# Turned query weights and contexts kept in another column order, and the first function table loaded at the start

**Trace summary.** One profiled execution on the slowest core, in us unless ns is written; L12 is line 12 of the kernel. 1 busy time (PEld: TensorE's weight loads), 2 busy tenths in 40 slices (PEclk: granted clock), 3 DMA queues, 4 the chain that ended last, 5 costly groups with the idle time before them and its releaser, 6 DMA issues.

```text
span 569.0 us, 6441 instructions; the slowest of 8 cores (547.9 to 569.0 us)
## 1 busy us (share of the span) xinstructions
PE 515.8 (91%) x2668; PEld 300.8 (53%) x2668; DVE 116.7 (21%) x185; ACT 141.2 (25%) x211; POOL 11.1 (2%) x12
## 2 busy tenths in 40 slices
PE   2999897999999799999999998999999989777674
PEld 1757562564555455577577776677767833111111
DVE  2342625501100151313011016201000010001012
ACT  3431525011200132324232224325312310001002
POOL 0000000520000000000000000000000000000000
PEclk9988887888888899999999999999999999999998
DMA  8799786696988999986997989999999999999991
GB/s 244 246 272 340 250 293 194 200 292 200 305 270 246 336 316 325 330 313 209 268 323 237 333 282 325 336 335 314 330 348 325 325 339 335 317 350 336 313 361 73
DMA packets 46365, 166.22 MB, mean 292 GB/s; under 512 B 5456, under 2 KB 5840, under 8 KB 46208
## 3 DMA queue, kind: packets, MB, share of 16 engines
q1 hardware_dynamic: 46320, 165.80, 89.3%
q10 hardware_dynamic: 16, 0.02, 0.0%
HBM read 165.25 MB, written 0.54 MB: 291 GB/s over the span
## 4 chain that ended last, share of the span: by engine, by line
PE 71%; DMA 18%; DVE 4%; ACT 4%; issue 2%; ACTq 0%; DVEq 0%; SPq 0%
PE bank L669 24%; DMA raw<-in_w_stream 17%; PE bank L659 13%; PE bank L660 11%; PE bank L661 11%; PE bank L787 5%; PE bank L733 2%; PE bank L858 2%; DVE slot L1119 1%; DMA raw<-in_x_t 1%; ACT k_swap L1023 1%; DVE xT_lo L1113 1%; PE bank L839 1%; PE bank L794 1%; PE bank L827 1%
## 5 line engine op out<-in xcount | busy, mean ns | idle before, releaser
L669 PE MATMUL bank<-raw,h 128*64 128x512 f32 x256 | 132.9, 651 | 0.2 <-DMA raw<-in_w_stream 0.2
L670 PE MATMUL bank<-raw,h 128*64 128x512 f32 x256 | 132.9, 651 | 0.0
L659 PE MATMUL bank<-xT_hi,slot 128*128 128x512 f32 x128 | 57.6, 450 | 16.8 <-DVE slot L1119 16.8
L669 PEld LDWEIGHTS bank<-raw,h 128*64 128x64 f32 x256 | 33.2, 145 | 60.4 <-issue 56.3
L1064 ACT ACTIVATE ctx_sb<-bank,g_cols 128x512 f32<-128x512 f32 x32 | 38.3, 1198 | 78.9 <-PE bank L661 78.9
L660 PE MATMUL bank<-xT_lo,slot 128*128 128x512 f32 x128 | 56.1, 438 | 0.0
L661 PE MATMUL bank<-xT_hi,slot 128*128 128x512 f32 x128 | 55.7, 436 | 0.0
L669 PE MATMUL bank<-raw,x_f 128*64 128x512 f32 x64 | 34.2, 616 | 13.4 <-DMA raw<-in_w_stream 13.0
L659 PEld LDWEIGHTS bank<-xT_hi,slot 128*128 128x128 f32 x128 | 27.9, 218 | 34.4 <-issue 28.9
L787 PEld LDWEIGHTS bank<-raw,ctx_sb 128*64 128x64 f32 x512 | 29.4, 137 | 14.8 <-issue 11.0
L669 PE MATMUL bank<-raw,m_f 128*64 128x512 f32 x64 | 31.1, 605 | 6.5 <-DMA raw<-in_w_stream 6.5
(11 more groups left out here) (156 smaller groups left out, 681.0 us busy)
## 6 DMA issues: line engine op xcount, KB each, us to landing
raw<-in_w_stream SPq DMA_DIRECT2D x292, 512.0 KB, 11.0
raw<-in_x_t SPq DMA_DIRECT2D x8, 512.0 KB, 8.9
raw<-in_x_n SPq DMA_DIRECT2D x8, 512.0 KB, 10.5
decay<-in_c_decay SPq DMA_DIRECT2D x1, 1024.0 KB, 13.4
h<-in_x_f SPq DMA_DIRECT2D x1, 512.0 KB, 7.2
x_row<-in_x_tok SPq DMA_DIRECT2D x1, 512.0 KB, 8.6
turn_sb<-in_c_turn SPq DMA_DIRECT2D x1, 512.0 KB, 7.4
g_rows<-in_g_final SPq DMA_DIRECT2D x2, 256.0 KB, 11.3
```

What stands on the lines that cost most here:

```text
L659: pe.matmul(acc, st_hi, mv_hi, start=first, stop=False)
L669: pe.matmul(acc[0:OWN, :], st, left, start=first, stop=last)
L670: return pe.matmul(acc[OWN:P, :], st, right, start=first, stop=last)
```

**Old kernel.**

| | us |
|---|---|
| median of 3 runs (573.09 to 575.09) | 574.32 |
| the profiled execution, device time | 570.82 |
| its span on the slowest core, core 7 | 569.0 |
| spans of the other cores | 547.9 to 566.6 |
| TensorE busy, of core 7's span | 515.8 (91%) |
| ScalarE busy / VectorE busy | 141.2 (25%) / 116.7 (21%) |
| moved by DMA | 166.22 MB, mean 292 GB/s |

**Computes.**

```python
h = rms_norm(x, g_mix)
q_a, k_a, v_a, z_a, q_b, k_b, v_b, z_b, g_a, g_b = split(h @ w_in)
y_a = moba_attention(q_a, k_a, v_a, rel_bias) * silu(z_a)
y_b = retention(q_b, k_b, v_b) * silu(z_b)
x = x + (sigmoid(g_a) * (y_a @ w_a) + sigmoid(g_b) * (y_b @ w_b)) @ w_out
x = x + sigmoid(rms_norm(x, g_ple) @ w_ple_gate) * (p @ w_ple_proj)
out = rms_norm(x, g_final)
```

**Change tried.** It does three things. The turned folded queries `qk_hi` and `qk_lo` are written in the order (f, b, n) in place of (f, n, b). ScalarE and VectorE now read `turn_bank` in steps of 16 bytes, and write runs of 64 numbers, one run for each b and f. The stationary columns of a `scores_a` step are then 128 neighbours (`tiles`). The eviction of a context walks in the order in which `ctx_sb` is laid out: it writes side by side, and reads PSUM in steps of 128 numbers, four at a time. And ScalarE gets a small `Square` ahead of everything else, on a constant that VectorE has set, before which its first function table is loaded. Number, kinds and sizes of all other instructions stay the same, and so does their order.

```diff
--- before.py
+++ after.py
@@ -568,6 +568,13 @@
             part = score_bank[:, kt * P:(kt + 1) * P].rearrange("p (h t b) -> p h b t", h=2, b=TT)
             return part[:, :, 0:n, :]
 
+
+        turned_fold = turn_bank[:, :].rearrange("p (f n b) -> p f b n", f=2, b=TT)
+
+        def by_block(folded, c, g):
+            half = CH // TT // 2
+            return folded[:, c % 2, :, :].rearrange("p f (b n) -> p f b n", b=TT)[:, :, :, g * half:(g + 1) * half]
+
         def pA_part(weights, kt, b):
             return weights[:, SEEN[kt] + b * P:SEEN[kt] + (b + 1) * P]
 
@@ -740,8 +747,7 @@
                     key_bank_empty(7)
                 for f in range(2):
                     ft = 2 * c + f
-                    hi = qk_hi[:, c % 2, f, :].rearrange("p (n b) -> p b n", b=TT)
-                    lo = qk_lo[:, c % 2, f, :].rearrange("p (n b) -> p b n", b=TT)
+                    hi, lo = tiles(qk_hi[:, c % 2, f, :]), tiles(qk_lo[:, c % 2, f, :])
                     for b in range(TT):
                         w = WIDTH[b]
 
@@ -919,6 +925,8 @@
         @block.scalar
         def _(act):
             act.wait_ge(consts_set, 2)
+
+            act.activation(root_warm[:, :], eps_col[:, :], ACT.Square)
             for e in PLAN:
                 kind = e[0]
                 if kind == "split":
@@ -1041,8 +1049,7 @@
                     act.wait_ge(fold_turned, n + 1)
                     if c >= 2:
                         act.wait_ge(scores_a_done, c - 1)
-                    act.activation(qk_hi[:, c % 2, :, g * 4 * OWN:(g + 1) * 4 * OWN],
-                                   turn_bank[:, :].rearrange("p (f n) -> p f n", f=2), COPY).then_inc(qk_hi_ready, 1)
+                    act.activation(by_block(qk_hi, c, g), turned_fold, COPY).then_inc(qk_hi_ready, 1)
                 elif kind == "exp":
                     b = e[1]
                     act.wait_ge(max_ready, b + 1)
@@ -1061,8 +1068,8 @@
                     if n >= CTX_RING:
                         act.wait_ge(step_done, W_OF["val", n - CTX_RING] + 1)
                     acc = bank[0] if n >= KT and n % 2 else bank[3]
-                    act.activation(ctx_sb[:, n % CTX_RING, :].rearrange("p (n b) -> p b n", b=TT),
-                                   acc[:, :].rearrange("p (b n) -> p b n", b=TT), COPY, scale=gmix_col[:, n % KT:n % KT + 1]
+                    act.activation(ctx_sb[:, n % CTX_RING, :].rearrange("p (n b) -> p n b", b=TT),
+                                   acc[:, :].rearrange("p (b n) -> p n b", b=TT), COPY, scale=gmix_col[:, n % KT:n % KT + 1]
                                    ).then_inc(ctx_ready, 1)
                 elif kind == "y_out":
                     if e[1] == 0:
@@ -1236,10 +1243,9 @@
                 elif kind == "fold_in":
                     c, g = e[1:]
                     n = 2 * c + g
-                    part = slice(g * 4 * OWN, (g + 1) * 4 * OWN)
                     dve.wait_ge(qk_hi_ready, n + 1)
-                    dve.tensor_tensor(qk_lo[:, c % 2, :, part], turn_bank[:, :].rearrange("p (f n) -> p f n", f=2),
-                                      qk_hi[:, c % 2, :, part].bitcast(F32), ALU.subtract).then_inc(qk_lo_ready, 1)
+                    dve.tensor_tensor(by_block(qk_lo, c, g), turned_fold, by_block(qk_hi, c, g).bitcast(F32), ALU.subtract
+                                      ).then_inc(qk_lo_ready, 1)
                 elif kind == "soft":
                     b = e[1]
                     w = WIDTH[b]
```

**After the run.** The kernel now needs 2.7% less time.

| | before | after |
|---|---|---|
| median of 4 runs, us | 574.03 (573.09 to 575.09) | 559.83 (555.54 to 560.83) |
| profiled execution / its span, us | 570.82 / 569.0 | 558.97 / 557.2 |
| ratio, with 95% interval | | 0.973 (0.967 to 0.979) |

The changed kernel is 14.2 us faster by the medians. The ratio is of fast runs alone, which leaves out one run after (560.83 us, in which one die's cores lagged at a lower clock), and by the means the gain is then 15.6 us. The forecast was 12.8 us less, 561.5 us in a range of 557.5 to 567.5.

What follows compares the result with a forecast made beforehand. TensorE was taken to bound 200 to 345 us and the DMA stream the rest. Scores 11.5, turned queries 0, contexts 0 and table load 1.3 make 12.8 us: 574.3 to 561.5 us, range 557.5 to 567.5.

Steps and rivals of the forecast that it cites:

- What bounds the kernel: TensorE limits 200 to 345 us, the DMA stream from 340 us on; 16 us of DMA time idle between 245 and 340.
- Part 1, the scores: Weight loads from neighbouring columns cut each of 8 scores steps from 5.77 to 4.14 us: 13.0 us, 11.5 counted.
- the 1.5 us taken off for DMA: Deduction from the scores' 13.0 us, estimated as half of the 3 us of DMA idle time left over in the stage.
- Part 2, the turned queries: Evictions reading PSUM in 16-byte steps stay at 598 ns on ScalarE and about 700 on VectorE: zero cost.
- The rival of slow PSUM reads: Each of 16 pairs of evictions comes 0.5 us later on ScalarE, losing 8 us: 569.5 us; chance 0.07.
- Part 3, the contexts: Contexts' eviction falls from 1198 ns to some 0.7 us, hidden in the whole time: zero counted, 0 to 0.5 us possible.
- Part 4, the table load: ScalarE's 1.28 us table load moves ahead of the first input block; first matmul earlier, gain 1.3 us, bounds 0 and 1.3.
- what is late next is the block itself: At the start, with the table load early, only the first input block at 6.2 us is waited for; all follows 1.28 us earlier.
- DMA becomes the limit inside the stage: DMA share between 245 and 340 us rises only to 0.90, total gain 8.3 us: 566.0 us; chance 0.20.
- The loads don't get faster: Something other than 16-byte steps slows the scores' weight loads; only the table's 1.3 us remain: 573.0 us; chance 0.05.
- The clock: Granted clock falls to 0.81 when the denser scores steps begin, adding 24 us: 584 us; chance 0.06.
- The prediction's own signs: 190 ns loads, 4.1 us scores steps, first matmul at 10.0 us, fold-stage DMA share above 0.95, no clock drop there.

Runs made afterwards that it cites:

- One pass less behind the stage: Changed kernel without the third matmul pass (low by high) of branch A's 16 context steps: 558.8 us, against 571.8 for the kernel before.
- one pass less inside it: Changed kernel without the third matmul pass (low by high) of the scores steps: 553.8 us, against 571.8 for the kernel before.
- the block order alone: Kernel before with only the turned queries written in (f, b, n) order, old context eviction and no early table load: 561.1 us against 572.6.
- the first half of the steps: Changed kernel with the new query order only for scores steps c = 0 to 3: 565.2 us, against 571.8 for the kernel before.
- the moved own steps: Changed kernel (547.0 us) replanned: scores step planned as 4.0 us gave 544.2; keys step planned as 5.9 or 6.6 us gave 550.9 or 569.7.
- the third job's chip: Changed kernel rerun unchanged beside three plans with other step durations: 547.0 us, against 561.5 for the kernel before.

**Why the prediction was right, and where it wasn't.**

- **What bounds the kernel.** It held: the stage up to 340 us is TensorE's, what follows is the stream's. One pass less behind the stage brought nothing that can be told from the scatter (14.1 us against 14.1 to 14.8), one pass less inside it only what DMA still had to give.
- **Part 1, the scores.** Forecast 4.14 us a step, measured 3.98; 13.0 us off the path, measured 8 x 1.79 = 14.3 at full clock. The prediction took two context steps as the yardstick, and so counted the join to the step before twice: the two halves of a scores step take 2.06 us (its first matmul 0.43) and 1.92 us (0.28). Whether the 1.5 us taken off for DMA were needed isn't settled: the block order alone gave 13.4 us at full clock, 0.9 less than 14.3 with an error of 0.8, and 11.5 by the medians.
- **Part 2, the turned queries.** It held: both evictions kept their durations to 1 ns. The rival of slow PSUM reads is refuted for steps of 16 bytes, and by `ctx_sb` (688 ns) also for steps of 512 bytes in inner runs of four.
- **Part 3, the contexts.** 688 ns against the 0.7 us taken, and zero in the time, as forecast.
- **Part 4, the table load.** Here a step failed: "what is late next is the block itself" named the first block of input. The first matmul also needs the first block of weights, and on seven of the eight cores of the changed kernel ScalarE waits for that, 0.28 to 1.32 us. Counted from the landing of the input block, the first matmul comes 0.7 us earlier in both kernels with the early load, and not 1.3. The rows of the first 13 us before could not show this wait, since the table load covered it. The size of this part in the whole time is not settled: the load alone measured 1.8 us at full clock, with 0.6 us of error.
- **The rivals.** "DMA becomes the limit inside the stage" would have given 566 us with a share of 0.90. Core 7 reached 0.98, and the first half of the steps was worth no less than the second. "The loads don't get faster" is refuted by 189 ns.
- **The clock.** The rival was that 0.81 comes back for the fold stage. It did stay on cores 0 and 1 until some 255 us, where core 7 of the kernel before had 1.00 from 200 us on, and that goes with the DMA share of 0.91 and 0.90 on these two. But it had also come later. Core 1 had 0.97 in the first 50 us and 0.95 in the next 50, core 7 before 0.90 and 0.79, and the means over the run are 0.937 and 0.938. Core 1 stood at 0.81 from 100 us on, long before its first scores step, so the denser scores didn't bring it. Whether they held it isn't settled. It wasn't held through the stage, and the sign of the result didn't turn.
- **The prediction's own signs.** Loads (201 ns, and 189 at full clock), steps and evictions came as named. Read to the letter, three signs went against it: the first matmul didn't come at 10.0 us, cores 0 and 1 had a clock below 1.00 in the stage and a DMA share below 0.95, and TensorE waited for DMA before the last scores step on two cores, 0.8 us on core 5 and 0.2 on core 2. The last one tells little, since cores 4 and 6 of the kernel before have such waits too, 1.4 and 1.5 us.

That the sum came out close is in part luck: a term too small by 1.3 us (the scores) stands against one too large by 0.6 us (the start). With both as measured it would have been 14.3 - 1.5 + 0.7 = 13.5 us. Measured were 14.2 us by the medians and 15.6 by the means, and without the 1.5 us for DMA the sum is 15.0. The runs don't decide between the two.

**What to carry to other kernels.**

When a serial stream feeds an engine, ask for each stage which of the two has idle time. A microsecond of the engine is worth a microsecond only in the stage in which the stream idles, and only up to that idle time, and the plan has to be told about it afterwards, or what is left of the idle time isn't used (2.8 us here). Moving work into idle time can also fail: the moved own steps brought 2.8 us in the fold stage and cost time in the first stage. Write operands in the order in which the stationary side reads them, and let the eviction out of PSUM do the reordering on its reading side. Before an early step is priced, look for everything that the first consumer needs, not only for what stood ahead of it in the trace.

**What the runs showed of the hardware.**

- A load of 128x128 float32 weights takes 189 ns from neighbouring columns, 196 ns from columns 8 bytes apart and 325 ns from columns 16 bytes apart.
- ScalarE's 128x512 eviction out of PSUM with a scale column takes 1198 ns if it writes SBUF in 16-byte steps, and 688 ns if it reads PSUM in 512-byte steps and writes in order.
- ScalarE's and VectorE's 128x512 evictions of the turned queries take 598 and 692 ns if they read PSUM in 16-byte steps, and 598 and 691 ns if they read in order.
- Where the reduced clock lasts, it lasts on pairs of cores (0 and 1, 2 and 3, and so on), not on whole dies: a profiled execution of the changed kernel had 0.81 on cores 0 and 1 from 100 to 245 us, and 0.94 to 1.00 on cores 2 and 3 of the same die. On the third job's chip no core kept it that long: the changed kernel needs 547 us there and 560 on the first chip.
